# A decoder trunk kernel: start of the dilated attention reordered, three feed-forward tiles fed before their norm

## What was changed

In the dilated stage the scores' first two pieces are issued ahead of the first gate product's handling and of the weight splits, the DMA part of `sample_tokens` becomes a step of its own (`sample_fetch`) that stands after all five pieces, and three gate products in place of two stand ahead of the first transposes. In the second feed-forward the input times its gain, without the reciprocal root, is split into `z_hl` and feeds the gate and up products 0 to 2; their results are multiplied by the reciprocal root on VectorE. The squares, the sum and the root of that norm come while these products run, and `h4` is made from step 2 on. The filler matmuls ("WARMERS") go from 10 and 12 to 20 and 0.

```diff
-    s += [("sample_tokens",), ("value", "b", 1, 8)] + gates[:1] + [("piece", 0, n) for n in range(len(DCHUNKS))]
-    s += [("exp", 0), ("recip", "b", 0)]
-    s += gates[1:2]
+    s += [("sample_tokens",), ("value", "b", 1, 8), ("ahead", gates[0]), ("piece", 0, 0), ("piece", 0, 1)]
+    s += [("splits_among_pieces",), gates[0]] + [("piece", 0, n) for n in range(2, len(DCHUNKS))]
+    s += [("sample_fetch",), ("exp", 0), ("recip", "b", 0)] + gates[1:3]
...
-    s += lagged("out") + [("own_norms", 0)]
+    s += lagged("out") + [("own_norms", 0), ("own_input",)]
     for f in range(F_TILES + 2):
         if f < F_TILES:
-            s += [("gate2", f), ("up2", f), ("silu2", f)]
+            s += [("gate2", f), ("up2", f)] + ([("own_sum",)] if f == 0 else []) + [("silu2", f)]
+        if f in (1, 2):
+            s += [("own_scale", f - 1)]
...
+        if f == 2:
+            s += [("own_low", 0), ("own_low", 1)]
...
+RAW_TILES = 3
...
-        WARMERS = [10, 12, 0]
+        WARMERS = [20, 0, 0]
...
+        def dve_raw_scale(dve, f):
+
+            dve.wait_ge(emptied["dve"], PRODUCTS["up2", f].empty)
+            for t in (g2, up2):
+                dve.tensor_tensor(t[:, f, :], t[:, f, :], rinv_o[:, :], ALU.mult).then_inc(raw_scaled, 1)
...
             act.activation(s_own[:, :], ps[0:NB, 5, 0:NHA + 3 * HPG], ACT.Copy).then_inc(tok_ev, 1)
+
+        def act_sample_fetch(act):
             wait_rows_free(act)
             act.wait_ge(qn_out, 16)
             for b in range(NB):
...
+                elif kind == "own_input":
+                    for part, at in enumerate(OWN_HALVES):
+                        act.wait_ge(on_scaled, KD + part + 1)
+                        act.activation(z_hl[:, at, 0, :], y_f[:, at, :], ACT.Copy).then_inc(on_hi, 1)
...
+                elif kind == "own_input":
+                    for part, at in enumerate(OWN_HALVES):
+                        dve.wait_ge(on_x, part + 1)
+                        dve.tensor_tensor(y_f[:, at, :], x_own[:, at, :], gains[:, 4, at].unsqueeze(2)
+                                          .broadcast_to([P, KD // 2, NO]), ALU.mult).then_inc(on_scaled, 1)
+                    for part, at in enumerate(OWN_HALVES):
+                        dve.wait_ge(on_hi, part + 1)
+                        dve.tensor_tensor(z_hl[:, at, 1, :], y_f[:, at, :], z_hl[:, at, 0, :].bitcast(F32),
+                                          ALU.subtract).then_inc(h4_ready, 1)
...
                     if step == ("gate2", 0):
+                        pe.wait_ge(on_root, 1)
+                        pe.wait_ge(h4_ready, 2)
+                    if step == ("gate2", RAW_TILES):
                         pe.wait_ge(on_root, 2)
-                        pe.wait_ge(h4_ready, 2)
-                    pe_own(pe, step, KD, lambda k: h4[:, k, :, :], P)
+                        pe.wait_ge(h4_ready, 4)
+                    source = z_hl if step[1] < RAW_TILES else h4
+                    pe_own(pe, step, KD, lambda k: source[:, k, :, :], P)
```

More of the change, by code:

```diff
@@ L219, in schedule @@
     gates = [("gates", n) for n in range(2 * KD)]
-    fill = {(h, part): [gates[2 + 7 * h + n]] for h in range(2) for n, part in enumerate((0, 1, 2, 3, 5, 6, 7))}
+    fill = {(h, part): [gates[3 + 6 * h + n]] for h, places in enumerate(((0, 1, 2, 3, 6, 7), (0, 1, 2, 3, 5, 6, 7)))
+            for n, part in enumerate(places)}
     after = {(0, 0): [("sample_products", 0)], (0, 4): [("sample_keys", 0)], (0, 7): [("sample_next", 1)],
@@ L236, in schedule @@
                 s += [("exp", h + 1)] if part == len(DCHUNKS) - 1 else []
-                s += [("query_rows", 1)] if (h, part) == (0, len(DCHUNKS)) else []
+                s += [("query_rows", 1)] if (h, part) == (0, 6) else []
                 s += [("recip", "b", h + 1)] if part == 5 else []
@@ L423, in splits_at @@
             place = max(place, first_use[n - AHEAD], first_use[WIDE_FROM])
-        step = steps[place]
-        at.setdefault(("splits_before_keys",) if step == ("key", "a", 1, 0, 0) else step, []).append(n)
+        elsewhere = {("key", "a", 1, 0, 0): ("splits_before_keys",), ("ahead", ("gates", 0)): ("splits_among_pieces",)}
+        at.setdefault(elsewhere.get(steps[place], steps[place]), []).append(n)
     return at
@@ L906, in build @@
             "squares", "sums", "roots", "recips", "normed", "x", "high", "h_ready"))
-        OWN_FREED = [("out", 0), ("out", 1), ("down2", 0)]
-        on_scaled, on_post = S("own_scaled"), S("own_post_normed")
-        WARMERS = [10, 12, 0]
+        OWN_FREED = [("out", 0), ("out", KD - 1), ("down2", 0)]
+        on_scaled, on_post, raw_scaled = (S("own_" + n) for n in ("scaled", "post_normed", "raw_scaled"))
+        WARMERS = [20, 0, 0]
         OWN_HALVES = [slice(0, KD // 2), slice(KD // 2, KD)]
@@ L915, in own_sum, with pe_own_sum @@
             return ps[:, PRODUCTS[OWN_FREED[n]].bank, 0:NO]
+        def pe_own_sum(pe, n):
+            pe.wait_ge(emptied["dve"], PRODUCTS[OWN_FREED[n]].empty)
+            for k in range(KD):
+                pe.wait_ge(on_sq, KD * n + k + 1)
+                last = pe.matmul(own_sum(n), ones[:, :], sq_own[:, k, :], start=(k == 0), stop=(k == KD - 1))
+            last.then_inc(on_sum, 1)
         def act_own_square(act, step, n, gain):
@@ L926, in act_own_square, with dve_times_rinv @@
             act.activation(y_f[:, m, :], y_f[:, m, :], ACT.Copy, scale=gains[:, gain, m:m + 1]).then_inc(on_scaled, 1)
+        def dve_times_rinv(dve, t, done):
+            dve.tensor_tensor(t, t, rinv_o[:, :].unsqueeze(1).broadcast_to([P, KD // 2, NO]), ALU.mult).then_inc(done, 1)
+        def dve_raw_scale(dve, f):
+            dve.wait_ge(emptied["dve"], PRODUCTS["up2", f].empty)
+            for t in (g2, up2):
+                dve.tensor_tensor(t[:, f, :], t[:, f, :], rinv_o[:, :], ALU.mult).then_inc(raw_scaled, 1)
         def own_kinds(n):
-            return [(0, 3, True), (1, 4, False)] if n == 0 else [(2, 5, True)]
+            return [(0, 3)] if n == 0 else [(2, 5)]
         lf_z_done, az_done, ez_done, l1_done, lf_done, lfm_done, cum_done, nct_done, nc_hi, nc_done, lf_out = (
@@ L1651, in _ @@
                     pool.wait_ge(emptied["dve"], PRODUCTS["up2", f].empty)
+                    if f < RAW_TILES:
+                        pool.wait_ge(raw_scaled, 2 * f + 2)
                     if f >= 4:
@@ L1815, in _ @@
                     act_sample_tokens(act)
+                elif kind == "sample_fetch":
+                    act_sample_fetch(act)
                 elif kind == "sample_next":
@@ L1854, in _ @@
                 elif kind == "own_norms":
[L1855 to L1859, removed]
+                    for n, _ in own_kinds(step[1]):
                         act.wait_ge(on_sum, n + 1)
@@ L1862, in _ @@
                                        ).then_inc(on_root, 1)
[L1863 to L1867, removed]
+                elif kind == "own_input":
+                    for part, at in enumerate(OWN_HALVES):
+                        act.wait_ge(on_scaled, KD + part + 1)
+                        act.activation(z_hl[:, at, 0, :], y_f[:, at, :], ACT.Copy).then_inc(on_hi, 1)
+                    for k in range(KD):
+                        act.wait_ge(on_x, 1 + k // (KD // 2))
+                        act.activation(sq_own[:, k, :], x_own[:, k, :], ACT.Square).then_inc(on_sq, 1)
+                elif kind == "own_sum":
+                    act.wait_ge(on_sum, 2)
+                    act.activation(root_o[:, :], own_sum(1), ACT.Sqrt, bias=eps_c[:, 0:1], scale=1.0 / D
+                                   ).then_inc(on_root, 1)
+                elif kind == "own_low":
+                    act.wait_ge(on_normed, 1 + step[1])
+                    act.activation(h4[:, OWN_HALVES[step[1]], 0, :], y_f[:, OWN_HALVES[step[1]], :], ACT.Copy
+                                   ).then_inc(on_hi, 1)
                 elif kind == "gate2":
@@ L1878, in _ @@
                     act.wait_ge(emptied["dve"], PRODUCTS["gate2", f].empty)
+                    if f < RAW_TILES:
+                        act.wait_ge(raw_scaled, 2 * f + 1)
                     act.activation(g2[:, f % 4, :], g2[:, f % 4, :], ACT.Silu).then_inc(g2_done, 1)
@@ L2096, in _ @@
                 elif kind == "own_norms":
[L2097 to L2103, removed]
+                    for n, gain in own_kinds(step[1]):
                         dve.wait_ge(on_root, n + 1)
@@ L2106, in _ @@
                         dve.wait_ge(on_rinv, n + 1)
-                        dve.wait_ge(on_scaled, [KD, KD + 2, 2 * KD + 2][n])
+                        dve.wait_ge(on_scaled, KD if n == 0 else 2 * KD + 2)
                         if n == 0:
@@ L2110, in _ @@
                         for part in range(2):
-                            t = y_f[:, OWN_HALVES[part], :]
-                            dve.tensor_tensor(t, t, rinv_o[:, :].unsqueeze(1).broadcast_to([P, KD // 2, NO]), ALU.mult
```

(25 more changed lines are left out.)

## The computation

```python
def rmsnorm(x, g):
    xf = x.astype(jnp.float32)
    y = xf * lax.rsqrt(jnp.mean(jnp.square(xf), axis=-1, keepdims=True) + EPS)
    return (y * g.astype(jnp.float32)).astype(x.dtype)

def half_ffn(x, pre_g, post_g, w_gate, w_up, w_down):
    h = rmsnorm(x, pre_g)
    u = jax.nn.silu(h @ w_gate) * (h @ w_up)
    return x + 0.5 * rmsnorm(u @ w_down, post_g)

def dilated_core(q, kv_g, bias, valid):
    s = jnp.einsum('bqhd,bqjhd->bqhj', q, kv_g[:, :, :, 0]).astype(jnp.float32) + bias
    s = jnp.where(valid[None, :, None, :], s, NEG_INF)
    m = jnp.max(s, axis=-1)
    e = jnp.exp(s - m[..., None])
    num = jnp.einsum('bqhj,bqjhd->bqhd', e, kv_g[:, :, :, 1].astype(jnp.float32))
    return num, jnp.sum(e, axis=-1), m
...
    x = half_ffn(x, p['ffn1_pre_g'], ...)
    h = rmsnorm(x, p['mix_pre_g'])
    qa, ka, va, logf, qb, kb, vb, ga, gb = in_projection(h, p['w_in'], p['b_f'])
    o_a = fox_prompt(qa, ka, va, logf)
    # three groups of dilated_core, combined into o_b
    x = merge_branches(x, o_a, o_b, ga, gb, p['mix_post_g'], ...)
    x = half_ffn(x, p['ffn2_pre_g'], ...)
```

## Where the time went without the edit

| | before |
|---|---|
| median of 3 runs | 1333.03 us |
| the profiled execution's own time | 1331.28 us |
| its span in the trace (slowest core) | 1329.4 us |
| TensorE busy | 1254.5 us, 94% |
| VectorE busy | 706.4 us, 53% |
| ScalarE busy | 482.0 us, 36% |
| GpSimd busy | 162.3 us, 12% |
| TensorE busy from 1030 to 1040 us | 1.38 us of 10 |
| TensorE busy from 1040 to 1050 us | 7.12 us of 10, granted clock 0.65 |
| TensorE busy from 1183 to 1194 us | 7.49 us of 11 (44 of its matmuls are filler) |
| TensorE busy from 1194 to 1316 us | all of it |

### One profiled run, no edit

The page is one execution under the profiler, slowest core; times in us unless marked ns, Lnnn a source line. Parts: engine busy times, 40 slices in busy tenths (PEclk is TensorE's granted clock), DMA queues, the critical chain, the costliest instruction groups (busy, mean ns, idle before and its releaser), DMA issues. The chain is left out here.

```text
span 1329.4 us, 17531 instructions; the slowest of 8 cores (1326.2 to 1329.4 us)
## 1 busy us (share of the span) xinstructions
PE 1254.5 (94%) x6926; PEld 1083.6 (82%) x6926; DVE 706.4 (53%) x1091; ACT 482.0 (36%) x847; POOL 162.3 (12%) x210
## 2 busy tenths in 40 slices
PE   6999999999999999999999899899999688889996
PEld 6788777777788888888888787798989687789996
DVE  6645252524253434343446786746454584668873
ACT  5321111111111111111125775444433353567773
POOL 0130100101101012101000000100001541301100
PEclk9999999999999999999999999999999797799999
DMA  6121233333321513111122443312133865648982
GB/s 222 51 66 51 52 70 65 75 64 67 60 70 48 118 57 111 48 48 48 48 83 93 129 75 96 102 49 90 37 113 111 227 175 170 175 143 260 286 261 49
DMA packets 45644, 138.41 MB, mean 104 GB/s; under 512 B 10219, under 2 KB 13965, under 8 KB 44595
## 3 DMA queue, kind: packets, MB, share of 16 engines
q1 hardware_dynamic: 31856, 113.27, 28.2%
q0 software_dynamic: 9152, 20.03, 7.9%
q10 hardware_dynamic: 4556, 3.99, 1.6%
HBM read 130.17 MB, written 9.75 MB: 105 GB/s over the span
## 5 line engine op out<-in xcount | busy, mean ns | idle before, releaser
L692 PE MATMUL ps<-h,w_hi 128*128 128x512 f32 (+2 forms) x832 | 327.3, 393 | 3.3 <-DVE w_lo L639 2.3
L693 PE MATMUL ps<-h,w_hi 128*128 128x512 f32 (+2 forms) x832 | 326.1, 392 | 0.0
L639 DVE TENSOR_TENSOR w_lo<-w_raw,w_hi 128x1024 fp32r<-128x1024 f32 (+1 forms) x209 | 259.4, 1247 | 123.3 <-ACT w_hi L633 121.2
L694 PE MATMUL ps<-h,w_lo 128*128 128x512 f32 (+2 forms) x832 | 324.0, 389 | 0.0
L633 ACT ACTIVATE w_hi<-w_raw 128x1024 fp32r<-128x1024 f32 (+1 forms) x209 | 215.5, 1041 | 188.7 <-PE ps L694 159.2
L692 PEld LDWEIGHTS ps<-h,w_hi 128*128 128x128 f32 x832 | 157.4, 189 | 41.6 <-issue 3.9
L694 PEld LDWEIGHTS ps<-h,w_lo 128*128 128x128 f32 x832 | 157.9, 190 | 34.2
L693 PEld LDWEIGHTS ps<-h,w_hi 128*128 128x128 f32 x832 | 157.4, 189 | 33.5 <-issue 0.5
L692 PE MATMUL ps<-u_hi,w_hi 128*128 128x512 f32 x352 | 137.6, 391 | 1.5 <-DVE u_lo L1958 1.4
L693 PE MATMUL ps<-u_lo,w_hi 128*128 128x512 f32 x352 | 137.1, 390 | 0.0
L694 PE MATMUL ps<-u_hi,w_lo 128*128 128x512 f32 x352 | 137.0, 389 | 0.0
(11 more groups left out here) (342 smaller groups left out, 1953.4 us busy)
## 6 DMA issues: line engine op xcount, KB each, us to landing
w_raw<-w_chunks SPq DMA_DIRECT2D x201, 512.0 KB, 4.8
x_quarter<-x_t POOLq DMA_DIRECT2D x4, 1024.0 KB, 7.9
x_quarter<-x_t SPq DMA_DIRECT2D x3, 1024.0 KB, 15.4
bias_rows<-bias_row POOLq DMA_DIRECT2D x3, 1024.0 KB, 45.4
w_raw<-w_chunks SPq DMA_DIRECT2D x8, 384.0 KB, 5.2
bias<-bias_rows POOLq DMA_DIRECT2D x8, 256.0 KB, 5.9
cache_rows<-cache_b ACTq DMA_DIRECT2D x4, 384.0 KB, 4.6
bias<-bias_rows POOLq DMA_DIRECT2D x8, 160.0 KB, 6.1
```

Of the source, the lines that this page charges most:

```text
L639: dve.tensor_tensor(lo_of[at][:, 0:w], raw_of[raw][:, 0:w], hi_of[at][:, 0:w].bitcast(F32), ALU.subtract).then_inc(w_lo_done, 1)
L692: pe.matmul(out, hi[:, n, :], r_hi, start=(first and n == 0), stop=False)
L693: pe.matmul(out, hi[:, n, :], r_lo, start=False, stop=False)
L694: last = pe.matmul(out, lo[:, n, :], r_hi, start=False, stop=(end and n == tiles - 1))
```

## On the chip

Slower: a run takes 0.55% more time than it did.

| | before | after |
|---|---|---|
| median | 1333.03 us | 1339.83 us (1339.51 to 1342.26, 5 runs) |
| ratio to before, 95% interval | | 1.0055 (1.0045 to 1.0066) |
| spans of the eight cores in the profiled run | 1326.2 to 1329.4 us | 1329.2 to 1340.4 us |

The kernel became slower, by 0.55%, some 7 us.

A forecast was written before the change was run, and what follows sets the result against it. TensorE was taken to set the pace except where it waits for others, and without a gap after 1194 us. 8 to 9 us in the dilated stage and 3.5 us at the second feed-forward, together about 12, gave 1321 us (1315 to 1329).

The forecast's parts named there:

- The start of the feed-forward: Second feed-forward: first product starts near 1190.4 us, not behind the full norm at 1193.94 us; 3.5 us gained.
- TensorE passes it on to the end: Second feed-forward: TensorE, busy to 1316 us, carries the 3.5 us of earlier start through to the kernel's end.
- VectorE's six extra scalings fit its slack: Second feed-forward: VectorE's six added scalings fit into its slack there; no cost in us given.
- The dilated stage: Start of that stage: first exponential near 1037.3 us in place of 1046.94 (9.6 us); 8 to 9 us remain after discount.
- the discount for the loads: Dilated stage: 3 us taken off for DMA engines 0.85 to 0.98 busy and samples' products perhaps holding VectorE.
- the third gate product: Dilated stage: a third gate product under the exponential and the division is worth up to 2 us more.
- The other side: Both stages: weight loads delay samples' reads, scalings delay weight splits; both gains lost, time near 1337 us.

The follow-up runs named there:

- the one with the early scaling: The full change, with the norm's result for tiles 3 to 21 scaled, rounded and subtracted right behind tile 0's activation: 0.9969 of the kernel before, median 1331.24 us.

## Looking back

### Why the prediction was wrong

**The main cause.** The change is slower because the norm's result for tiles 3 to 21 of the second feed-forward is made too late. Its scaling, rounding and subtraction stand behind tiles 1 and 2 in the order of VectorE and ScalarE: the two scalings had their input at 1202.56 us and ran at 1208.77 and 1213.44 us, and TensorE stands 7.49 us before tile 3. With this work put right behind tile 0 and nothing else altered, the wait is gone and the kernel took 1331.24 us in place of 1339.83 (0.9969 of the kernel before in place of 1.0055); the stretch from the norm's root to the last root fell from 144.71 to 134.73 us, where the kernel before has 134.65.

**The start of the feed-forward: right.** The prediction worked out that the first product would start 3.5 us sooner behind the root, since only a gain product, a copy and a subtraction were left ahead of it. It came 6.71 us behind the root in place of 10.15, on every core: 3.4 us.

**"TensorE passes it on to the end": the step that failed.** The prediction took the stage behind that start as an unbroken stretch of TensorE, unchanged by the change. It never asked when the first tile on normalized input could start. Four things were missed there: 7.5 us of standing before tile 3; 1.75 us for the norm's sum, which moved from the norm into TensorE's stretch between tiles 0 and 1; 1.6 us of lower clock in the first tile, behind a 2.28 us gap that the 20 filler matmuls don't close; and 2.7 us of lower clock behind the long gap. With the late work moved up, the first and the last went: 10.0 us came back from root to root. With 30 fillers besides, the clock stays at 2.4 GHz, and only the sum is left: the first product to the last root takes 126.07 us, 1.6 over the kernel before, and the part as a whole gains 1.9 us from root to root.

**"VectorE's six extra scalings fit its slack": right in amount, wrong as a test.** With the norm's result made behind tile 0 they are all there and TensorE doesn't wait for them. But slack summed over a stage says nothing of an engine that stands in its order behind another's activation: in the change the activations of tiles 0, 1 and 2 were 4.5 to 4.7 us apart, and what stood behind them came that much later.

**The dilated stage: the mechanism right, the size wrong.** The prediction had the first exponential 9.6 us sooner and 8 to 9 us of gain in the stage, with 3 us taken off for full DMA engines. ScalarE's 7 us at the step of the samples' queries, behind which the first score pieces waited, are gone as described, but the first exponential came 5.9 us sooner and the stage gained 2.3 us in the change, 3.5 us in the trace of that part alone, whose time is 0.9970 (0.9941 to 1.0000). The term mis-sized is the discount for the loads. The prediction had VectorE read the first score pieces at about 1031 us; on core 2, where the stage began 1.6 us later than before, it read the first at 1035.41 us, having stood 3.29 us (2.8 in the mean of the cores) for head 0's bias, which earlier landed under ScalarE's wait and which the prediction didn't look at. This wait is most of the 3.7 us missing at the first exponential, though no run took it away. And ScalarE's waits for weight loads rose from 0.5 to 10.5 us: the DMA engines were already 0.85 to 0.98 busy there, and the same bytes had to pass in less time. With 0.98 MB of bias left out, that wait fell by 3.35 us, what the bytes take at 290 GB/s; with two gate products ahead of the first transposes in place of three it stayed, at 9.7 us. In its section "Key Constraints" the page "Trainium Kernel Development and Optimization" of the Trainium skill states that transfers issued from SyncE's, ScalarE's and GpSimd's queues run on the same 16 DMA engines and interleave; this agrees, as leaving out a load of GpSimd's queue shortened the wait for SyncE's. How much of the wait reaches the kernel's end isn't settled: the second exponential gained 1.1 of those 3.35 us. The up to 2 us that the prediction gave the third gate product aren't shown either: the stage took 0.9 us longer without it, less than the cores differ.

**The other side.** The way to a slower kernel that the prediction named, late samples' reads and weight splits held up by the scalings, is not the one that came; its 1337 us were near by chance.

### What to carry to other kernels

When a product is moved ahead of its normalization, the schedule has a second deadline: the first product that does need the normalized input. Work out when its last writer runs in its engine's own order, with all that stands ahead of it and the other engines that those steps wait for, and put that work directly behind the value it needs.

Taking a wait away shows the waits that lay under it. Before counting its whole length, list every transfer that was landing meanwhile, and ask whether the bytes behind it can pass in the shorter time.

### What the runs showed of the hardware

A gap of 2.28 us behind 4.6 us of filler matmuls was followed by the lower clock on all eight cores, in the changed kernel and in the one with the early scaling. On the slowest core with the early scaling the granted clock was 0.50 of full speed (1.2 GHz) from 1190.3 to 1195.3 us, against 1.00 in the same place when the filler reached up to the first product. From root to root that is worth 1.6 us on six of the cores and 1.95 us in the mean, about half of the 3.4 us that the earlier start brings. The kernel before has a gap of 1.63 us at this place: on seven cores the clock stayed at 1.00 in the 5 us behind it, and on one (core 1) it fell to 0.50, seen from 1194.99 to 1197.49 us.
